# An eight-core encoder block: two key chunks put first, squares of x taken from the transposed x, a fourth buffer of high halves in exchange for a ring buffer

## The edit

- The order of the mixer's chunks begins with two key chunks; then come three GLU groups, the third key chunk, the last GLU group and the fourth key chunk. The values keep their places (chunks 24, 29, 34, 39).
- The first two key chunks are loaded and split in quarters, the first together with quarters of the transposed x; TensorE waits for each quarter by itself. The core's own tokens come after chunk 1.
- The four token-major loads of x are gone. ScalarE squares the transposed x (16 pieces of 128x512), VectorE sums four pieces at a time (four reductions of 128x2048), and 16 narrow matmuls by a constant column finish the sum over partitions after chunk 18.
- Four buffers `w_high` in place of three, six ring buffers in place of seven.
- Nearly all places of the mixer's small work move by one or two chunks.

```diff
@@ plan_order
-    for n in range(DQ):
-        order += [("glu", n, q) for q in range(DQ)] + [("k", 0, n)]
+    for k, units in ((0, ()), (1, (0, 1, 2)), (2, (3,)), (3, ())):
+        order.append(("k", 0, k))
+        for n in units:
+            order += of("glu", n)
...
-N_HIGH = 3
-N_RING = 7
-PIECED = (0, *range(N_CHUNKS - 2, N_CHUNKS))
+N_HIGH = 4
+N_RING = 6
+PIECED = (0, 1, *range(N_CHUNKS - 2, N_CHUNKS))
...
-GLU_DVE_AT = (6, 11, 16, 21)
-CONV_AT = (16, 16, 21, 21, 21, 21, 26, 26, 31, 31, 31, 36, 36, 36, 36, 36)
+GLU_DVE_AT = (9, 13, 17, 22)
+CONV_AT = (17, 17, 22, 22, 22, 22, 32, 32, 37, 37, 37, 37, 42, 42, 42, 42)
-KV_AT = (2, 6, 11, 16)
-X_SQUARE_AT = (6, 11, 16, 17)
-X_LOAD_AFTER = (4, 7, 14, 16)
-X_MS_AT = 19
-K_EVACUATE_AT = 22
-K_SQUARE_AT = (23, 24)
-K_MS_AT = 25
-K_NORM_AT = 26
-K_ROPE_AT = 26
+KV_AT = (None, None, 5, 16)
+XT_LOAD_AFTER = {0: 1, 4: 2, 11: 3}
+X_SUM_AT = (None, 4, 8, 17)
+X_TOTAL_AT = 18
+X_MS_AT = 22
+K_EVACUATE_AT = 23
+K_SQUARE_AT = (24, 25)
+K_MS_AT = 26
+K_NORM_AT = 27
+K_ROPE_AT = 27
 TURN_K_AT = (26, 28)
 KT_STORE_AT = (29, 31)
-Q_DVE_AT = 31
-TURN_Q_AT = 31
-QT_STORE_AT = 34
+Q_DVE_AT = 32
+TURN_Q_AT = 33
+QT_STORE_AT = 37
-SCORES_AT = 37
-MAX_AT = SCORES_AT + 3
+SCORES_AT = 38
+MAX_AT = SCORES_AT + 4
...
@@ load (SyncE)
                         if c == 0:
-                            k = slice(KQ * n, KQ * n + KQ)
-                            sp.dma_start(loc_x[:, k, :], xt_loc[:, k, :]).then_inc(xtloc_loaded[n], 16)
+                            sp.dma_start(kv_x[:, n, :], xt_all[:, n, :]).then_inc(xt_piece_loaded[n], 16)
...
-                if kind == "glu" and n > 0 and q == 0:
-                    load_xt(n)
                 load(c, w_in[group, q])
-                if c == 1:
-                    load_xt(0)
-                if c in X_LOAD_AFTER:
-                    load_xtok(X_LOAD_AFTER.index(c))
+                if c == LOC_LOAD_AFTER:
+                    sp.dma_start(loc_x[:, :, :], xt_loc).then_inc(xtloc_loaded, 16)
+                if c in XT_LOAD_AFTER:
+                    load_xt(XT_LOAD_AFTER[c])
@@ split (ScalarE)
                         if c == 0:
-                            loc_high_of(kk)
+                            act.wait_ge(xt_piece_loaded[kk], 16)
+                        elif c == 1 and kk == 0:
+                            act.wait_ge(xt_loaded[1], 16)
+                        if c <= 1:
+                            kv_high_of(KQ * c + kk)
+                            x_square(KQ * c + kk)
...
+            def kv_high_of(k):
+                act.activation(kv_high[:, k, :], kv_x[:, k, :], ACT.Copy, scale=col("g_mix", k)
+                               ).then_inc(kv_high_ready, 1)
+
+            def x_square(k):
+                if k % KQ == 0 and k > 0:
+                    act.wait_ge(x_summed, k // KQ)
+                act.activation(x_sq[:, k % KQ, :], kv_x[:, k, :], ACT.Square).then_inc(x_squared, 1)
...
-                act.activation(x_tok[t % 2][:, :], x_tok[t % 2][:, :], ACT.Square,
-                               accum_out=x_ss[:, t:t + 1]).then_inc(x_squared, 1)
@@ VectorE
             def kv_low_of(k):
                 dve.wait_ge(kv_high_ready, k + 1)
+                dve.wait_ge(x_squared, k + 1)
...
+            def x_sum_of(n):
+                dve.wait_ge(x_squared, KQ * n + KQ)
+                dve.tensor_reduce(x_sum[:, n, :], x_sq[:, :, :].rearrange("p k t -> p t k"), AX.X,
+                                  ALU.add).then_inc(x_summed, 1)
@@ kv_chunk (TensorE)
-                pe.wait_ge(low_split, pieces_done(c))
                 for kk in range(KQ):
                     k = KQ * q + kk
+                    pe.wait_ge(low_split, pieces_done(c, kk))
                     pe.wait_ge(kv_low_ready, k + 1)
...
+                if i == X_TOTAL_AT:
+                    pe.wait_ge(x_summed, DQ)
+                    pe.wait_ge(glu_evacuated, 2)
+                    for t in range(TT):
+                        for n in range(DQ):
+                            ins = pe.matmul(bank[5][:, t:t + 1], x_sum[:, n, P * t:P * t + P], mean_w[:, 0:1],
+                                            start=n == 0, stop=n == DQ - 1)
+                    ins.then_inc(x_totalled, 1)
```

More of the change, by code:

```diff
@@ L74, in plan_order, with of @@
     order = []
-    for n in range(DQ):
-        order += [("glu", n, q) for q in range(DQ)] + [("k", 0, n)]
+    def of(kind, n):
+        return [(kind, n, q) for q in range(DQ)]
+    for k, units in ((0, ()), (1, (0, 1, 2)), (2, (3,)), (3, ())):
+        order.append(("k", 0, k))
+        for n in units:
+            order += of("glu", n)
     for n in range(2):
-        order += [("q", n, q) for q in range(DQ)] + [("v", 0, n)]
+        order += of("q", n) + [("v", 0, n)]
     for n in range(N_GATE):
-        order += [("gate", n, q) for q in range(DQ)]
+        order += of("gate", n)
         if n < 2:
@@ L122 @@
 N_COLS = _at
-GLU_DVE_AT = (6, 11, 16, 21)
[L126 to L129, removed]
-CONV_AT = (16, 16, 21, 21, 21, 21, 26, 26, 31, 31, 31, 36, 36, 36, 36, 36)
-CONV_BIAS_AT = (28, 40)
-KV_AT = (2, 6, 11, 16)
-X_SQUARE_AT = (6, 11, 16, 17)
-X_LOAD_AFTER = (4, 7, 14, 16)
-X_MS_AT = 19
-K_EVACUATE_AT = 22
-K_SQUARE_AT = (23, 24)
-K_MS_AT = 25
-K_NORM_AT = 26
-K_ROPE_AT = 26
+LOC_LOAD_AFTER = 1
+LOC_AT = 1
+LOC_SUM_AT = 2
+LOC_MS_AT = 6
+GLU_DVE_AT = (9, 13, 17, 22)
+GLU_SIGMOID_AT = (13, 23)
+GLU_PRODUCT_AT = (13, 23)
+TURN_C_AT = (13, 22)
+C_STORE_AT = (17, 26)
+CONV_AT = (17, 17, 22, 22, 22, 22, 32, 32, 37, 37, 37, 37, 42, 42, 42, 42)
+CONV_BIAS_AT = (34, 43)
+KV_AT = (None, None, 5, 16)
[8 more added lines that the diff above has]
+K_ROPE_AT = 27
 TURN_K_AT = (26, 28)
 KT_STORE_AT = (29, 31)
-Q_DVE_AT = 31
-TURN_Q_AT = 31
-QT_STORE_AT = 34
-GATE_LOAD_AT = 28
-V_STORE_AT = 42
-SCORES_AT = 37
-MAX_AT = SCORES_AT + 3
+Q_DVE_AT = 32
+TURN_Q_AT = 33
+QT_STORE_AT = 37
+BGLU_LOAD_AT = 5
+PARAMS_LOAD_AT = 10
+BQK_LOAD_AT = 21
+GATE_LOAD_AT = 29
+V_STORE_AT = 43
+SCORES_AT = 38
+MAX_AT = SCORES_AT + 4
 EXP_AT = MAX_AT + 1
 NORM_AT = EXP_AT + 1
[L154 to L157, removed]
+TURN_AT = SCORES_AT + 4
+PT_AT = TURN_AT + 4
+SUM_AT = TURN_AT + 2
+O_AT = SUM_AT + 4
 LN_MEAN_AT = 44
-LN_SUB_AT = 47
+LN_SUB_AT = 48
 LN_VAR_AT = 49
-LN_ROOT_AT = 52
+LN_ROOT_AT = 53
 LN_SPREAD_AT = 53
-LN_SCALE_AT = 56
+LN_SCALE_AT = 57
 SILU_AT = 58
@@ L210, in plan_slots @@
     return ([(-1, N_CHUNKS)] * N_RING
-            + [(-1, 12)]
-            + [(0, 26)]
+            + [(-1, 10)]
+            + [(1, 26)]
             + [(V[q], N_CHUNKS) for q in range(1, DQ)] * 2
@@ L253, in pieces_done, with build @@
     return before + (kk + 1 if c in PIECED else 1)
-def build(nc, xt_all, x_all, xt_loc, x_loc, w_in, w_attn_o, w_conv_o, w_out, w_up, w_down, cols, b_in, qk_g,
+def build(nc, xt_all, xt_loc, x_loc, w_in, w_attn_o, w_conv_o, w_out, w_up, w_down, cols, b_in, qk_g,
           g_final, rope_all, rope_loc, token_mask, y):
@@ L327, in build @@
         m_low = at("m_low", [KD, MIX], F32R, r_loc + KD * MIX * 4)
-        x_tok = [at(f"x_tok{b}", [D], F32, (r_k, r_kt)[b]) for b in range(2)]
+        x_sq = at("x_sq", [KQ, SEQ], F32, r_k)
+        x_sum = at("x_sum", [DQ, SEQ], F32, r_bias)
         k_tok = at("k_tok", [TT, ATTN_KV], F32, r_k)
@@ L382, in build @@
         mask = tiny("mask", 1)
-        x_ss = tiny("x_ss", TT)
         x_ms = tiny("x_ms", TT + 1)
@@ L425, in build @@
         xt_loaded = [sem(f"xt_loaded{n}") for n in range(DQ)]
-        xtloc_loaded = [sem(f"xtloc_loaded{n}") for n in range(KQ)]
+        xt_piece_loaded = [sem(f"xt_piece_loaded{k}") for k in range(KQ)]
+        xtloc_loaded = sem("xtloc_loaded")
         gain_loaded = sem("gain_loaded")
@@ L444, in build @@
         loc_summed = sem("loc_summed")
-        xtok_loaded = [sem(f"xtok_loaded{t}") for t in range(TT)]
         x_squared = sem("x_squared")
+        x_summed = sem("x_summed")
+        x_totalled = sem("x_totalled")
         meansq_ready = sem("meansq_ready")
@@ L652, in _ @@
             pool.wait_ge(gain_loaded, 16)
+            pool.wait_ge(xtloc_loaded, 16)
             for n in range(KQ):
                 k = slice(KQ * n, KQ * n + KQ)
-                pool.wait_ge(xtloc_loaded[n], 16)
                 pool.tensor_tensor(loc_xg[:, k, :], loc_x[:, k, :],
@@ L740, in loc_squares @@
             def loc_squares():
+                act.wait_ge(xtloc_loaded, 16)
                 for n in range(KQ):
                     k = slice(KQ * n, KQ * n + KQ)
-                    act.wait_ge(xtloc_loaded[n], 16)
                     act.activation(loc_sq[:, k, :], loc_x[:, k, :], ACT.Square).then_inc(loc_squared, 1)
+            def kv_high_of(k):
[5 more added lines that the diff above has]
+                act.activation(x_sq[:, k % KQ, :], kv_x[:, k, :], ACT.Square).then_inc(x_squared, 1)
             def kv_highs(n):
@@ L748, in kv_highs @@
                 for k in range(KQ * n, KQ * n + KQ):
[L749 to L755, removed]
```

(49 more changed lines are left out.)

## What the kernel has to compute

```python
h = rmsnorm(x, norm_mix_g)                     # the factor 1/rms(x) of a token
z = h @ w_in + b_in                            # w_in 2048 x 8192
q, k, v, cv, gates = split(z)                  # 1024, 512, 512, 2048, 4096 columns
q = apply_rope(rmsnorm(q, q_norm_g)); k = apply_rope(rmsnorm(k, k_norm_g))
a = block_attention(q, k, v) @ w_attn_o
u, ug = split(cv); c = depthwise_conv(u * sigmoid(ug), conv_dw_w)      # 31 taps
c = silu(layernorm(c)) @ w_conv_o
x = x + (sigmoid(g_A) * a + sigmoid(g_C) * c) @ w_out
h2 = rmsnorm(x, norm_ffn_g)
gt, val = split(h2 @ w_ffn_up)                 # 2 x 5632 columns
x = x + (silu(dwconv3(gt)) * val) @ w_ffn_down
y = rmsnorm(x, norm_final_g)
```

## Baseline

| | |
|---|---|
| time, median of 3 runs (lowest to highest) | 832.52 us (832.03 to 834.46) |
| the profiled execution: its own time, its span on the slowest core | 826.15 us, 824.1 us |
| busy: TensorE (PE), VectorE (DVE), ScalarE (ACT) | 711.1, 655.1, 545.1 us |
| mean granted TensorE clock of the eight cores | 0.971 to 0.984 |
| DMA | 253.19 MB, mean 307 GB/s |
| weight chunks of `w_in` | 63 whole ones of 1024.0 KB, the first one in four pieces |
| transposed x, token-major x | 4 loads of 1024.0 KB each |
| chain that ended last | PE 35%, DMA 28%, issue 14%, DVE 13%, ACT 7% |

### One profiled run, no edit

The page is one execution under the profiler, slowest core; times in us unless marked ns, Lnnn a source line. Parts: engine busy times, 40 slices in busy tenths (PEclk is TensorE's granted clock), DMA queues, the critical chain, the costliest instruction groups (busy, mean ns, idle before and its releaser), DMA issues.

```text
span 824.1 us, 8127 instructions; the slowest of 8 cores (817.9 to 824.1 us)
## 1 busy us (share of the span) xinstructions
PE 711.1 (86%) x3114; PEld 472.7 (57%) x3114; DVE 655.1 (79%) x554; ACT 545.1 (66%) x537; POOL 40.1 (5%) x39
## 2 busy tenths in 40 slices
PE   2879978797899998999999998997868788787776
PEld 2657755574666665566565666655555555554553
DVE  3466688885958778878899989998887879788786
ACT  4366546625357788756788868876666766667675
POOL 2100000202000000000051000000000000000000
PEclk9899989997999999999999999999999999999999
DMA  8999997538699998999999999999999999999992
GB/s 259 288 341 333 338 345 235 174 133 277 208 290 317 330 291 282 330 342 346 340 325 332 346 342 330 340 342 342 343 330 338 343 346 332 340 334 340 338 326 81
DMA packets 36749, 253.19 MB, mean 307 GB/s; under 512 B 4349, under 2 KB 5183, under 8 KB 6463
## 3 DMA queue, kind: packets, MB, share of 16 engines
q1 hardware_dynamic: 35458, 248.80, 90.6%
q10 hardware_dynamic: 1252, 3.87, 1.7%
HBM read 252.13 MB, written 0.52 MB: 307 GB/s over the span
## 4 chain that ended last, share of the span: by engine, by line
PE 35%; DMA 28%; issue 14%; DVE 13%; ACT 7%; SPq 1%; POOL 1%; ACTq 0%; POOLq 0%; DVEq 0%
DMA w_raw<-w_down_dram 12%; PE bank L1423 9%; PE bank L1424 9%; PE bank L1425 9%; DMA w_raw<-w_in_dram 9%; DVE w_low L1061 6%; ACT w_high L726 4%; DMA w_raw<-w_up_dram 4%; DMA g_fin<-g_final_dram 4%; PE bank L1434 2%; DVE conv_prod L1143 2%; DVE conv L1147 2%; PE bank L1435 2%; PE bank L1592 1%; PE bank L1485 1%
## 5 line engine op out<-in xcount | busy, mean ns | idle before, releaser
L1061 DVE TENSOR_TENSOR w_low<-w_raw,w_high 128x2048 fp32r<-128x2048 f32 x225 | 513.7, 2290 | 146.6 <-ACT w_high L726 145.5
L726 ACT ACTIVATE w_high<-w_raw 128x2048 fp32r<-128x2048 f32 x225 | 429.8, 1914 | 224.2 <-PE bank L1425 74.1
L1423 PE MATMUL bank<-w_high,loc_high 128*66 128x512 f32 (+1 forms) x224 | 96.5, 431 | 32.9 <-DVE w_low L1061 17.9
L1434 PE MATMUL bank<-w_high,h_pair 128*128 128x512 f32 x176 | 73.1, 416 | 24.2 <-DVE w_low L1061 24.1
L1434 PE MATMUL bank<-w_high,u_pair 128*128 128x512 f32 x168 | 71.0, 423 | 26.2 <-DVE w_low L1061 26.0
L1424 PE MATMUL bank<-w_low,loc_high 128*66 128x512 f32 (+1 forms) x224 | 92.9, 415 | 0.0
L1425 PE MATMUL bank<-w_high,loc_low 128*66 128x512 f32 (+1 forms) x224 | 92.3, 412 | 0.0
L1423 PE MATMUL bank<-w_high,h_high 128*66 128x512 f32 x176 | 70.3, 399 | 9.9 <-DVE w_low L1061 9.5
L1435 PE MATMUL bank<-w_low,h_pair 128*128 128x512 f32 x176 | 69.6, 396 | 0.0
L1425 PE MATMUL bank<-w_high,h_low 128*66 128x512 f32 x176 | 69.4, 394 | 0.0
L1424 PE MATMUL bank<-w_low,h_high 128*66 128x512 f32 x176 | 69.3, 394 | 0.0
(11 more groups left out here) (196 smaller groups left out, 826.7 us busy)
## 6 DMA issues: line engine op xcount, KB each, us to landing
w_raw<-w_up_dram SPq DMA_DIRECT2D x88, 1024.0 KB, 32.9
w_raw<-w_in_dram SPq DMA_DIRECT2D x63, 1024.0 KB, 12.4
w_raw<-w_down_dram SPq DMA_DIRECT2D x43, 1024.0 KB, 33.7
w_raw<-w_out_dram SPq DMA_DIRECT2D x16, 1024.0 KB, 20.7
w_raw<-w_attn_o_dram SPq DMA_DIRECT2D x8, 1024.0 KB, 6.5
w_raw<-w_conv_o_dram SPq DMA_DIRECT2D x8, 1024.0 KB, 9.5
kv_x<-xt_all_dram SPq DMA_DIRECT2D x4, 1024.0 KB, 25.8
x_tok<-x_all_dram SPq DMA_DIRECT2D x4, 1024.0 KB, 24.6
```

Source lines behind the costliest of these rows:

```text
L726: act.activation(high, w_raw[s][:, :], ACT.Copy).then_inc(high_split, 1)
L1061: dve.tensor_tensor(low[:, :], raw[:, :], high, ALU.subtract).then_inc(low_split, 1)
L1423: pe.matmul(ps, high[:, k0 + kk, :], wh, start=start, stop=False)
L1434: pe.matmul(ps, both, w_high[:, c % N_HIGH, part], start=first and kk == 0, stop=False)
```

## Expected

TensorE and what feeds it were to bound the mixer up to about 220 us, the weight stream from about 340 us. Terms 5 + 6 + 5 + 3 + 2 - 3 - 2 = 16 us gave 817 us, range 806 to 830.

## On the chip

New time over old: 0.9939, so faster.

The changed kernel took 827.04 us (median of 5 runs, 824.86 to 840.06) beside 832.52 us for the kernel before: ratio 0.9939 with a 95% interval of 0.9921 to 0.9957, so 5.1 us faster. In a second comparison on another chip it was 827.26 beside 835.71 us, ratio 0.989 (0.984 to 0.994). The forecast was 817 us, 16 us faster; the direction is right, and the gain forecast is three times the one measured (1.7 times that of the second comparison). The changed kernel's profiled execution took 828.55 us (span 826.5 us).

The account below looks back on a forecast made before the run.

Parts of the forecast that it names:

- waits of 19 us: TensorE, first 240 us: 5 us at the start, 6 and 3 us for low halves, about 5 us for q.
- one ring buffer fewer: Weight stream once it is the limit: 1 MB less ahead, 3 us back.
- the early start: First matmul: quarters of x and of a key chunk cut its 14.9 us wait to about 10, 5 us saved.
- waits for low halves: Early mixer: two key chunks of 48 matmuls cover the stream's lead, taking about 6 of 16.9 us waited.
- the reductions: VectorE: four new reductions at 2.28 us each, 9 us mostly in slack, 2 us put on the path.
- the later place of q: Mixer: q's transposes come one chunk later against their rotation; about 5 of 5.7 us waited go.
- fewer pauses at the low clock: TensorE: fewer pauses spare about 2 us at the low clock of 0.82 seen beside them.
- the terms of the order: Early mixer: 5 us at the start and 6 us of low-half waits saved, less 2 us for reductions.
- the low estimate for the buffers: Fourth high buffer evens out small work, about 3 us of later low-half waits; smaller ring gives 3 us back.
- the keys' rotation: TensorE's wait for the keys in the mixer: 5.5 us stay, as their steps move with the fourth buffer.
- the prediction's rule: Mixer up to about 220 us: a microsecond counts where TensorE stands still, and the whole stream shifts with it.
- the removed 4 MB: Token-major x loads in the mixer: worth little by themselves, since transfers do not hold it up to about 220 us.

## Looking back

### Why the prediction had the direction right and the size wrong

The prediction said that up to about 220 us TensorE and what feeds it hold the mixer, that a microsecond saved there shifts the end by a microsecond, that waits of 19 us would go, and that one ring buffer fewer would give 3 us back: 832.5 to 817 us. Measured was 827.0 us (ratio 0.9939, interval 0.9921 to 0.9957), and 0.989 (0.984 to 0.994) in a second comparison. On cores with the full clock (mean granted clock above 0.96; the others, in pairs, had about 0.945 or less) the span fell from 820.7 to 814.2 us, 6.5 us, in the second comparison, and in the first from 820.5 us (one execution) to 819.1. That the time fell at all was forecast with the right sign, but not for the reasons that carried most of the forecast, and so in part by luck.

**Main cause.** The gain comes from the exchange of a ring buffer for a fourth buffer of high halves, and the new order adds nothing to it. In the old order with only the buffers exchanged, full-clock cores ended at 813.0 us, 8.0 us before the kernel before on the same chip and no later than the whole change (814.2 us in the second comparison, 819.1 in the first).

**The step that failed.** The prediction gave 11 us to the order: 5 us for the early start and 6 us of waits for low halves that two key chunks put first would take away, less 2 us for the reductions. Both were to reach the end. To the exchange of buffers and the later place of q it gave 5 + 3 - 3 = 5 us. The last 2 us were for fewer pauses at the low clock. Measured were 8.0 us for the exchange alone, with q where it was, and about -1 us for the order on top of it: the terms of the order are what failed, and the low estimate for the buffers hid a part of that. Between the kernel with only the buffers exchanged and the changed one, on full-clock cores, this happened:

- TensorE began 6.7 us earlier (7.8 in place of 14.5 us).
- The waits for low halves did not shrink: 16.9 us before, 12.1 with the buffers alone, 11.9 with the order too. What was booked to the keys put first had no effect, and the fall of 5 us belongs to the fourth buffer.
- The wait for the transposes of q (5.7 us before, 3.4 with the buffers alone) went. The wait for the keys' rotation grew by 2.5 us and a wait of 1.6 us for a GLU product is new. All waits to 240 us together fell from 35.6 to 29.4 us.
- Of these 6.2 us, 16 narrow matmuls that sum the squares over the partitions took 3.6 us of TensorE. The values ended 2.8 us earlier.
- From the values' end to the first FFN matmul it took 186.3 us in place of 182.9, and the last stage 0.7 us more. So the lead was gone: the end came 1.2 us later.

With the attention's small work put back to its old places and 12 of the 16 narrow matmuls left out (a kernel that leaves out a part of the sum), the full-clock cores ended at 807.8 us: 6.4 us before the changed kernel and 5.2 us before the exchange of buffers alone. So the order does gain something once these costs are off TensorE's path, and as built it did not.

**A wrong reading at the start.** The prediction held that up to about 220 us the transfers are not the limit, from one row at 180 to 200 us (205 GB/s). The row of 20 to 120 us of the same core of the kernel before reads otherwise, and so does what ScalarE waited for from 0 to 120 us:

```profile
20.00:120.00 100.00, 87.74 (x368) 64.85 (x368) 61.99 (x45) 57.79 (x50) 5.64 (x10) 0.91 0.99 329
```

```profile
ACT w_high L726 <- DMA w_raw<-w_in_dram: 36.8, 13, 12.0
```

The stream ran at 329 GB/s with a DMA share of 0.99, nearly the 340 GB/s of the late stages, and ScalarE waited 36.8 us for chunks. In that stretch transfers and TensorE are close to each other, so a lead of TensorE at the start may be lost in waiting for chunks; that it was the transfers was not shown by itself. That a part of such a lead is lost was: with the first matmul held back by 22.5 us, the last key matmul came only 14.9 us later. From there on the prediction's rule holds: the values ended 14.6 us later and the kernel 13.6 us later. VectorE, called nearly full from 100 to 220 us, was busy for 82.5 of the 100 us from 120 on.

**What was right.** The ring buffer costs 3 us: the last stage took 395.9 us with seven ring buffers, 399.1 to 399.9 with six and 402.1 with five (the changed kernel's first profile, 402.5 with six, apart), and a chunk of 1.05 MB at 339 GB/s is 3.1 us. The start came at 7.8 us in place of 14.4 (5 us expected, 6.6 found), and the wait for q went. That the removed 4 MB are worth little was not tested: no run brought them back, and the low rates of the changed kernel (119 to 248 GB/s from 80 to 160 us) are those without them.

**Which terms were mis-sized.** TensorE's waits in the first 240 us fell from 42.4 to 29.4 us, by 13 and not by 19. The keys' rotation was to stay at 5.5 us, "as their steps move with the fourth buffer"; TensorE waited 8.0 us for it. From VectorE's reading of the key sums to the first transpose it is 30.3 to 30.4 us in the kernel before, with the buffers alone and after the change. What differs is when the sums are read: 3.6 us after the last key matmul with only the buffers exchanged, 5.9 us after it in the changed kernel. There the read stands one chunk later in VectorE's order, and 1/rms, which it needs, now comes from the squares, whose root GpSimd began only then (core 7 in the changed kernel's second profile; start, duration):

```profile
124.98 3.21 POOL L654 TENSOR_TENSOR x_rstd<-x_ms,neg_half 128x4 f32<-128x4 f32 x1 [31.61 <-DVE x_ms L1241]
```

```profile
128.29 1.41 DVE L1179 SCALAR_TENSOR_TENSOR k_tok<-bank,x_rstd,b_qk 128x512 f32<-128x512 f32 x2 [0.35 <-issue]
```

On this core the last key matmul started at 122.6 us. With the first matmul 22.5 us later the wait for the rotation was 7.8 us, so it is not TensorE's lead that made it grow. Moving these steps with the buffer gave back 2.3 us of what the buffer had won; which of the two moves weighs more was not tried alone.

The new wait for the first GLU product needs the token mask, whose load was issued at about 58 us in place of 15 us and landed about 20 us later. The 16 matmuls with one moving column had stood in the sum as nothing because their results are narrow. They took 3.6 us, and behind them the granted clock fell (on one core to 0.62 over 4.5 us in which TensorE was busy all the time), so 6 to 13 of the next 48 matmuls ran at the lower level of 1.2 GHz, on 24 of 28 full-clock cores. Those 48 matmuls took 12.2 us in place of 10.8; with 12 of the 16 narrow ones left out none of them was slowed on any core. So the narrow matmuls cost nearer 5 us than 3.6. The four reductions took 3.85 us each on VectorE in place of 2.28; what they cost at the end was not measured by itself. The attention's last weighted sum had been moved one chunk ahead of its partner on VectorE: TensorE waited 2.9 us for it in place of 1.3. Against the kernel before, the profiles add up to 12.5 us gained by the values' end, 1.9 us given back up to the FFN and 4.0 in the last stage; 6.7 are left, beside 6.5 in the timed spans.

**The clock.** The prediction took it that fewer pauses spare low clock. On the full-clock cores there is little of it and none of the order's: in the first 240 us the mean granted clock was 0.94 before, 0.95 with only the buffers exchanged, and 0.94 and 0.955 in the two profiles of the changed kernel. And in the changed kernel's first profile cores 0 and 1 waited only 17.5 us and still ended their values at 233 us, 4 us after the cores that waited 28 us: the granted clock of core 1 was 0.71 to 0.81 in every 20 us from 40 to 180 us, and TensorE was busy there for 131 of the 140 us. In the second comparison such cores ended at 825.3 us beside 814.2, and they also occur in the kernel before (830.5 beside 820.7). The Trainium skill, in "TensorE: Matmul & The Clock Gate", Part 1 on the clock gate, tells of a peak-current limiter that takes a whole die to 13/16 of the clock when three or more of its cores run dense matmuls. The low rows agree with such a level; but in this profile it was two cores of a die and not the whole die, and the measurement decides. What sets it off was not tried. The profile of before had no such core, and its execution took 826.15 us, the median 832.52. The other executions before without such a core took 825.7 to 829.1 us, so this is the likely reason: a part of the difference between a forecast from that profile and a measured time is of this kind.

**The first profile's last stage.** It took 402.5 us in place of 399.9 in the second profile of the same kernel. The stream ran at 337 GB/s there and at 339 in the second, by estimate 2.4 us over the rest; two other kernels with the same order had 339. The order of chunks is not the cause; what is was not found. With it stays open why full-clock cores gained only 1.4 us in the first comparison and 6.5 in the second: of the 4.2 us between the two profiles, 1.5 lie before the values' end and 2.6 in the last stage.

### What to carry to other kernels

When a change trades buffers and order at once, run the buffers alone in the old order first: here two constants gave the whole gain, and the new order with the old buffers, its small work placed for four high ones, took 896 us. Charge every small operation that moves onto the limiting engine by a row of its kind, not by the size of its result: 16 matmuls of one column cost TensorE more than a ring buffer. When a chain of fixed length follows, as the 30.3 us from the key sums to their transposes, look up what starts it: here it began 2.3 us later after the last key matmul, and TensorE waited that much longer at its end. And read the transfer rate of the stretch where the gain is to be made, not of a later one.

### What the runs showed of the hardware

- Pairs of cores (0 and 1 in two profiles of the changed kernel, 2 and 3 in one of the old order) had a mean granted clock of 0.945 to 0.948; they ended 11 and 14 us after the full-clock cores in two of these profiles and 5.5 us in the changed kernel's first. Of 32 timed executions of the kernel before, 8 had no such core; of 15 of the changed kernel, 5.
- Behind 16 matmuls of one moving column (3.6 us, TensorE busy before and after them) 6 to 13 of the next 48 matmuls ran at the lower granted clock on 24 of 28 full-clock cores; behind four of them none did on eight cores.
- A reduction over 128x2048 elements took 2.28 us where each sum runs over neighbouring elements and 3.85 us where its four elements lie 2 KB apart. The first writes 66 sums a partition and the second 512; which of the two differences costs the time was not tried.
- GpSimd's four products of 128x256 took 0.74 us each before the change. After it, beside VectorE's splits, three of them took 0.74 to about 1.2 us and one 7.85 us, 10.9 us together (core 7). VectorE's 128x512 low halves of x took 0.74 us each before; after the change most took 0.75 us, and those that ran beside GpSimd's products up to 1.31 us. The Trainium skill, in "SBUF — State Buffer", section "SBUF: two separate sides", says that GpSimd and a VectorE operation with two inputs in SBUF take turns on one port pair under an exclusive lock. By that rule both can grow when they meet, and the rows agree.
